# Matrix instructions on a tile of ones in TensorE's waits, x's transposes ahead of modulation slots, and bank evictions ahead of h's rounding

**Profiler page.** The page is one execution under the profiler, slowest core; times in us unless marked ns, Lnnn a source line. Parts: engine busy times, 40 slices in busy tenths (PEclk is TensorE's granted clock), DMA queues, the critical chain, the costliest instruction groups (busy, mean ns, idle before and its releaser), DMA issues.

```text
span 1904.8 us, 33313 instructions
## 1 busy us (share of the span) xinstructions
PE 1831.2 (96%) x13890; PEld 1698.6 (89%) x13890; DVE 902.3 (47%) x1102; ACT 730.4 (38%) x886; POOL 52.8 (3%) x109
## 2 busy tenths in 40 slices
PE   6899999998889999999998999999999999999997
PEld 3778988886559999998986999999999999999996
DVE  3355743334764434444348344444444445565565
ACT  2332233323663343334446333333333334454453
POOL 0001000004210000000000000000000000000000
PEclk9999999999999999999999999999999999999999
DMA  9996768874454454546874664544444445444541
GB/s 304 338 362 204 277 246 316 316 258 163 165 181 163 157 174 154 171 159 247 304 265 161 232 231 151 172 160 164 166 158 172 154 154 177 156 154 156 176 156 50
DMA packets 189564, 382.20 MB, mean 201 GB/s; under 512 B 8773, under 2 KB 9245, under 8 KB 189183
## 3 DMA queue, kind: packets, MB, share of 16 engines
q1 hardware_dynamic: 185744, 378.04, 56.7%
q0 software_dynamic: 1312, 2.58, 0.4%
q10 hardware_dynamic: 2424, 0.37, 0.1%
HBM read 376.15 MB, written 4.81 MB: 200 GB/s over the span
## 4 chain that ended last, share of the span: by engine, by line
PE 91%; DVE 4%; ACT 3%; issue 1%; DMA 1%; SPq 0%; ACTq 0%; DVEq 0%
PE bank L559 27%; PE bank L561 26%; PE bank L560 26%; PE bank L569 4%; DVE w_lo L1394 1%; ACT w_hi L980 1%; PE bank L615 1%; DMA ada<-in_w_ada 1%; PE bank L860 1%; PE bank L794 1%; PE bank L577 1%; PE bank L777 0%; PE bank L808 0%; PE bank L812 0%; PE bank L760 0%
## 5 line engine op out<-in xcount | busy, mean ns | idle before, releaser
L559 PE MATMUL bank<-a_lo,w_hi 128*128 128x288 f32 x3648 | 1088.3, 298 | 23.4 <-DVE a_lo L1542 5.8
L560 PE MATMUL bank<-a_hi,w_hi 128*128 128x288 f32 x3648 | 1080.0, 296 | 0.0
L561 PE MATMUL bank<-a_hi,w_lo 128*128 128x288 f32 x3648 | 1076.2, 295 | 0.0
L1394 DVE TENSOR_TENSOR w_lo<-raw,w_hi 128x2048 fp32r<-128x2048 f32 x244 | 559.1, 2292 | 751.1 <-ACT w_hi L980 750.4
L980 ACT CAST w_hi<-raw 128x2048 fp32r<-128x2048 f32 x244 | 465.4, 1907 | 836.9 <-PE bank L561 836.8
L559 PEld LDWEIGHTS bank<-a_lo,w_hi 128*128 128x128 f32 x3648 | 687.2, 188 | 43.6 <-issue 24.1
L561 PEld LDWEIGHTS bank<-a_hi,w_lo 128*128 128x128 f32 x3648 | 690.7, 189 | 0.0
L560 PEld LDWEIGHTS bank<-a_hi,w_hi 128*128 128x128 f32 x3648 | 688.6, 189 | 0.0
L569 PE MATMUL bank<-ada,cT 128*32 128x512 f32 x544 | 68.3, 642 | 6.2 <-DMA ada<-in_w_ada 6.2
L1506 DVE TENSOR_TENSOR a_lo<-hid,a_hi 128x1152 fp32r<-128x1152 f32 x44 | 59.4, 1352 | 14.8 <-ACT a_hi L1010 14.8
L1010 ACT CAST a_hi<-hid 128x1152 fp32r<-128x1152 f32 x44 | 50.7, 1153 | 4.4 <-PE bank L561 4.4
(11 more groups left out here) (300 smaller groups left out, 1040.0 us busy)
## 6 DMA issues: line engine op xcount, KB each, us to landing
raw<-in_w_ffn_in SPq DMA_DIRECT2D x88, 1024.0 KB, 4.9
raw<-in_w_in SPq DMA_DIRECT2D x80, 1024.0 KB, 6.0
ada<-in_w_ada SPq DMA_DIRECT2D x68, 1024.0 KB, 8.6
raw<-in_w_ffn_out SPq DMA_DIRECT2D x44, 1024.0 KB, 5.1
ada_o<-in_w_ada SPq DMA_DIRECT2D x26, 1024.0 KB, 8.9
raw<-in_w_o SPq DMA_DIRECT2D x16, 1024.0 KB, 5.2
raw<-in_cache_k SPq DMA_DIRECT2D x16, 512.0 KB, 4.4
raw<-in_cache_v SPq DMA_DIRECT2D x16, 512.0 KB, 4.3
```

Source lines behind the costliest of these rows:

```text
L559: pe.matmul(acc, w_hi[buf][:, a, cols], lo[:, kt, :], start=first and a == 0, stop=False)
L560: pe.matmul(acc, w_hi[buf][:, a, cols], hi[:, kt, :], start=False, stop=False)
L561: mm = pe.matmul(acc, w_lo[buf][:, a, cols], hi[:, kt, :], start=False, stop=last and a == SK - 1)
L1394: tt(w_lo[buf][:, :, :], raw[s][:, :, :], w_hi[buf][:, :, :].bitcast(F32), ALU.subtract).then_inc(raw_turn, 1)
```

**Old kernel.**

- three runs, median (lowest, highest): 1903.54 us (1899.2, 1907.0)
- the profiled execution, its own time: 1906.39 us
- its span, first to last instruction: 1904.8 us
- PE busy: 1831.2 us, 96% of the span
- DVE, ACT busy: 902.3 us, 730.4 us
- DMA: 382.20 MB, 201 GB/s over the span
- mean granted clock of PE: 0.991

**Reference program.**

```python
mods = silu(c) @ w_ada + b_ada          # 9 condition rows (1 prompt, 8 samples), six parts of 2048
sh1, sc1, gt1, sh2, sc2, gt2 = split(mods, 6)
h = rmsnorm(x, g_pre1) * (1 + sc1) + sh1
q, k, v, f, u, B, C, gA, gB = split(h @ w_in)
y = B * conv3_causal(C * u)
attn = forgetting_attention(q, k, v, log_sigmoid(f + b_f), paged cache)
m = (sigmoid(gA) * (attn @ w_oa) + sigmoid(gB) * (y @ w_ob)) @ w_o
x = x + gt1 * rmsnorm(m, g_post1)
x = x + gt2 * rmsnorm(swiglu(rmsnorm(x, g_pre2) * (1 + sc2) + sh2), g_post2)
```

**Change tried.** Three things are changed. First, a helper `keep_warm(times)` issues matrix calls of `ones` on `ones`, 128 x 256 in plain float32, into bank 6, whose result nobody reads; it is called in eleven places, 36 calls in all: 7 ahead of the wait for c's rows, 4 ahead of x's transposes, 2 and 1 around group 0's last slot, 2, 2, 2 and 1 behind the slots of group 1, 6 ahead of the first product, 4 behind the attention, and 5 ahead of the feed-forward part. Second, x's first eight tiles are transposed ahead of group 0's first slot and the others ahead of the second and third; DVE copies all 16 tiles and does its part of the inverse root (`first_root`) before it copies the small inputs. Third, in chunk 0 ACT evicts two of product 4's banks ahead of `split_h(1)`, and in chunks 1 and 2 DVE evicts product 5c+3 ahead of `h_lo(c+1)`.

```diff
@@ TensorE
+            def keep_warm(times, out=bank[6]):
+
+                for _ in range(times):
+                    pe.matmul(out[:, 0:TP], ones[:, 0:P], ones[:, 0:TP], start=True, stop=True)
+
             pe.wait_ge(consts, 1)
+            keep_warm(7)
             pe.wait_ge(s_c, 32)
...
             pe.wait_ge(cT_ready, 1)
             pe.wait_ge(ada_copied, 1)
-            for q in range(SK):
-                ada_slot(q, 1)
-                for kt in range(SK * q, SK * q + SK):
-                    turn_x(kt)
-                if q == 1:
-                    turn_rows_in()
+            keep_warm(4)
+            for kt in range(KT // 2):
+                turn_x(kt)
+            ada_slot(0, 1)
+            for kt in range(KT // 2, KT // 2 + 4):
+                turn_x(kt)
+            ada_slot(1, 1)
+            for kt in range(KT // 2 + 4, KT):
+                turn_x(kt)
+            turn_rows_in()
+            ada_slot(2, 1)
+            keep_warm(2)
+            ada_slot(3, 1)
+            keep_warm(1)
             pe.wait_ge(vec_ready, 1)
             ada_transpose(0)
...
-            ada_group(1)
+            pe.wait_ge(ada_copied, 2)
+            for q in range(SK):
+                ada_slot(q, 2)
+                keep_warm(2 if q < SK - 1 else 1)
             ada_transpose(1)
+            keep_warm(6)
             round_product(0)
...
             pair_and_sequence(PAGE_TURNS - 1, 1, False)
+            keep_warm(4)
             pe.wait_ge(O_lo, SB + 1)
...
                 ada_slot(q, 1, ada_t, ada_t_full)
+            keep_warm(5)
@@ ScalarE
-            def first_round(n):
-                for mt in range(MT):
+            def first_round(n, m0=0, m1=MT):
+                for mt in range(m0, m1):
...
             split_round(5)
+            first_round(4, 0, 2)
             split_h(1)
-            first_round(4)
+            first_round(4, 2)
             split_round(6)
@@ VectorE
-            for kt in range(KT // 2):
-                copy_x(kt)
-            copy_rows_in()
-            for kt in range(KT // 2, KT):
+            for kt in range(KT):
                 copy_x(kt)
             first_root()
+            copy_rows_in()
             add_first(0)
...
                 prepare_shift(c + 1)
+                later_round(CUT * c + 3)
                 h_lo(c + 1)
-                later_round(CUT * c + 3)
                 split_round(CUT * c + 5)
```

**Effect.** New time over old: 0.991, so faster.

The changed kernel takes 1885.83 us (median of four runs, 1884.32 to 1887.34), against 1901.62 us for the kernel before in the same comparison. The ratio is 0.991, with a 95% interval from 0.989 to 0.994. The forecast was 1885.0 us. The kernel before scatters more than the changed one: beside the runs further down its medians were 1905.27 to 1905.63 us, and the changed kernel, run again beside one of them, was 20.4 us faster.

A forecast was written before the change was run, and what follows sets the result against it. PE bound the kernel, running at half clock early, which held back group 1's loads. Terms of -12.0, -1.6, -4.4, -1.6 and -0.5 summed to -20.1 us, giving 1886.3 or 1883.4 by base; forecast 1885, 8 in 10 within 1879 to 1898.

The forecast's parts named there:

- The last slot then lands at about 36.4: Group 1's last weight slot, paced by loads at 387 GB/s, would be done at 37.3 against 49.34: 12.0 us sooner.
- slot 3 is done at about 27: Group 0's last modulation slot, with PE at full pace, done about 27 us, early enough to issue group 1's last load.
- The spare 4 us: Margin between group 0's slot 3 being done, about 27, and the latest issue of group 1's last load, about 31.
- I take it that it rises and stays: Assumption that PE reaches full clock at the calls on ones and keeps it while x is transposed; no separate size.
- At the slow pace it is done near 38, and nothing is won: Group 0's slot 3 if PE stays at half clock: done near 38 us, with no early gain.
- Product 0: First product at full pace from its start, instead of 0.24 us an instruction until about 58.2: 1.6 us won.
- Evictions and the clock at product 14: Chunks 1 and 2: earlier bank evictions save 2.2 us each, 4.4 in all; no clock fall in chunk 2 saves 1.6.
- Behind the attention: Four calls in PE's 2.0 us wait, ahead of products at half clock: -0.5 us taken, between -2.4 and +1.7.
- Ahead of the feed-forward part: Five calls take 2.2 of a 2.9 us wait: nothing won, at most +1.7 us if slow.
- the first (PE stays slow among x's tiles): Early part: PE stays at half clock during x's transposes, only later terms remain, 6 to 9 us; 1897; chance 0.22.
- The second (the DMA as the bound behind group 1): Up to group 5: loads at 359 GB/s land late, 2.5 us are lost, giving 1888; chance 0.12.
- The third (calls paid at the slow pace): Calls don't raise the clock and cost 0.93 us each; +3.0 us, 1909, slower than before; chance 0.04.

**Why the prediction was right.**

The mechanism held: PE's slow pace had held back the issue of group 1's loads, and the changed kernel is paced by their landing. The steps, as the prediction put them:

- **"The last slot then lands at about 36.4"**: it landed at about 37.7. That is the term that was mis-sized, -12.0 predicted, -10.5 measured. The rate was right (387 GB/s from 16 to 44 us), but by then 12.7 MB had moved, half a megabyte more than the 12.2 MB counted. The likely surplus is the further weight slots that SP issues at 28.06, which share the DMA; no view here tells whose bytes came first. From the slot's end at 38.79 to the product at 44.23 there were the 5.4 us that were taken over from before.
- **"slot 3 is done at about 27"**: 27.6. A tile of x took 0.54 us and not 0.43; a call on ones took 0.53 in a pair and 0.46 in the longer rows, where 0.45 was assumed. The spare 4 us covered both. That the first seven calls would themselves be slow the prediction had allowed for.
- **"I take it that it rises and stays"**: it did. But the reason given was half of it. The prediction let the calls do the work and gave the order no part of its own. Its other case, "At the slow pace it is done near 38, and nothing is won", never came up: in none of the three runs without the first calls did PE stay slow. Slot 3 was done at 30.1, 32.2 and 33.4 there, since PE rose among x's tiles anyway and had done half of them ahead of slot 0; the first product was 9.7, 8.8 and 6.4 us sooner than before. Conversely the calls alone won nothing. What the calls add is that the rise comes early, within the first seven of them or at their end (they took 4.74 to 6.13 us in the nine traces that have them, and what follows starts at full pace), and that the pace outlasts the waits.
- **Product 0** at full pace: -1.6 predicted, -1.5 measured.
- **Evictions and the clock at product 14**: -4.4 and -1.6 predicted, that is -2.2 in chunk 1 and -3.8 in chunk 2; -2.4 and -3.9 by the two landmarks, and 5.7 us alone by the ratio.
- **Behind the attention**: -0.5 predicted, between -2.4 and +1.7. Measured -1.4 in the first trace by the landmarks: the calls ran at half clock and delayed the product by 0.9 us, but the clock rose ahead of the products. In the second trace it never fell. Ahead of the feed-forward part 0 was right: 22.0 us lie between the traces both ahead of the calls and behind them.
- **Not foreseen**: 1.6 us at the transposes of `suf`, where before's traced run was at half clock and this one was not. No edit touches it, and over all fourteen traces these transposes took 1.91 to 3.54 us (3.50 in the run with five further calls, whose program is the changed one up to there), so it is chance.

The sum was -20.1 against the trace's -22.1: too much by 1.5 in the early part, too little by 0.9 behind the attention, by 1.6 at `suf` and by 0.7 among the cache pages; the rest are tenths. That the forecast lies 0.8 us from the median is partly luck: these misses go both ways, one of them by chance alone, and the base between the traced run and the median was a choice, where the medians of the kernel before were 1901.6 to 1905.6 us.

Of the rivals, the first (PE stays slow among x's tiles) fell: they ran at full pace, eight of them (24 instructions) in 4.36 us. By the Trainium skill's rule that transposes don't count for the full clock ("TensorE: Matmul & The Clock Gate", Part 4) PE would have fallen back there, and it did not. The opposite isn't shown either. Without the first calls eight tiles in a row, 6.92 us, left PE slow in all three runs, and each rise among x's tiles (at 22.3, 28.2, 28.3 and 36.0 us) came 0.5 to 1.6 us behind a modulation slot; whether x's tiles alone can raise the clock stays open. The second (the DMA as the bound behind group 1) fell: the trace moved 386 GB/s from 44 to 90 us, and PE waited for no slot there. That is above the 358 GB/s that "DMA: Bandwidth & Descriptors", Specifications, of the Trainium skill gives as one core's limit, by halving what two cores share; here one core ran. The third (calls paid at the slow pace) is what happened with the calls alone, where the 3.7 us wait behind them undid the rise.

**What to carry to other kernels.**

Dummy matrix calls pay where they reach up to the next real work: one that ends 3.7 us short bought nothing, and one on the path costs its 0.5 us or, at half clock, twice that. First look whether real work can be moved into the wait; here that gave 12.8 us together with the evictions, and the calls then 7.6 us, with the first product at 44.0 to 44.8 us in each trace that had them all. And a releaser in a profile is inferred: before filling a wait, see whether the named instruction is really what the waiting one reads, or whether a loop turns there.

**What the runs showed of the hardware that was not expected.**

- PE's rise to the higher clock came at another time in two runs of one program, about 22.3 and 28.2 us, with the same instructions ahead of it.
- Its fall scatters too. Behind the 2.3 us wait ahead of the output products the granted clock was 0.50 in the changed kernel's first trace (865.7 to 869 us) and 1.00 in its second. Ahead of the feed-forward part, in kernels without the five calls there, a wait of 2.9 us was followed by 0.50 in one trace (the second run without calls, 1007.8 to 1011 us) and by 1.00 in the four others. One trace with or without half clock at a place therefore shows little.
- The granted clock reads 1.00 in the first 30 us of before, while the spacing shows half pace; durations had to decide.
- The turn of the feed-forward part's second loop cost PE 4.2 to 4.4 us ahead of 22 products, while the turns of the loop before it, of eight products each, show no such wait: from 1005 to 1700 us PE was busy for 693.7 of 695 us. The longer loop has 1056 matrix instructions a turn, the shorter 384. Whether that is why the one turn costs and the others don't was not tested.
- A full DMA moved 386 to 387 GB/s from 16 to 90 us without a drop.
